# Linear attention with transposed projections woven into its loop, and an end without joins, in a hybrid decoder step on eight cores

## The chip, the cores and the metric

The kernel runs on the 8 cores of one Trainium2 chip, the same program on each with its own data; the cores do not talk to each other. The time is that of the slowest core, in microseconds (us), from device timestamps. A core has TensorE (PE, matrix products into PSUM, with a separate row for weight loads, PEld), VectorE (DVE), ScalarE (ACT), GpSimd (POOL, which here issues the weight DMAs and masks some keys) and SyncE (SP, which issues the other DMAs). Each runs its own instructions in order and waits on semaphores. In the profile PEclk is the granted TensorE clock as a share of full speed: 1.0 is 2.4 GHz, 0.5 is 1.2 GHz, and values between are a mix over the stretch.

## The reference, cut to what matters

```python
h = rmsnorm(x, g_norm1)
q, k, v, g, a_lr, glu_a, glu_b, gate_a, gate_b = split(h @ w_in)
log_a = log_sigmoid(a_lr @ w_a2 + b_a) / 16          # per head and key channel
o, s_new = gla_chunked(q / 16, k, v, log_a, s_gla)   # S_t = diag(a_t) S_{t-1} + k_t^T v_t ; o_t = q_t S_t
y_a = (rmsnorm(o, g_gla_norm) * silu(g)) @ w_o_gla
c = depthwise_conv31(glu_a * sigmoid(glu_b)) + b_dw
y_b = silu(layernorm(c)) @ w_pw2
x = x + (sigmoid(gate_a) * y_a + sigmoid(gate_b) * y_b) @ w_out
x = x + square(relu(rmsnorm(x, g_norm2) @ w_ff1)) @ w_ff2
y = rmsnorm(x, g_final)
```

The model width is 2048, with 4 heads of 256 key and 512 value channels and a hidden width of 8192. There are four prompts of 2048 tokens and 128 samples of 4 tokens that carry a state of 4 x 256 x 512 each. Two cores share a prompt: each computes 1024 rows, and one of them first needs the state that the other's rows leave. Every core also has 16 samples, 64 rows. So a core works on 1088 rows: eight blocks of 128 and one of 64 (block 8, the samples).

## The kernel before, in words

The program is a sequence of stages, each engine having one function per stage (`pe_prefix`, `pe_gla`, `pe_conv`, `pe_mix`, `pe_mlp`, and so on). Stages are separated by `barrier(k)`, where every engine but POOL drains and waits for the others. Within a stage the engines meet through counters (`Tally`): an instruction that finishes a named step raises one, and `wait_ge` waits for a named step. `Banks` plans, in the order of PE's program, which of the eight PSUM banks each group of products writes, and `free` waits until the bank's former content has been read.

Weights come as slabs of 2048 rows x 512 columns, cast from fp32 to bf16 by POOL's DMAs into two slots (`wslot`), in the order of the list `loads`. A slab is loaded when the slab before it in that slot has been used up. Two more slots hold the first head's slabs `qk` and `v`.

- **Opening** (`pe_prefix`). Eight blocks of the preceding 1024 rows are normalized (`act_rms_stat`, `scaled`), transposed on PE (`pe_block`) and copied out; then come the low-rank decay input (`lowrank`, which needs `walr`, 16 columns of w_in), keys with their decays, and from these the starting state `S_all` of each head. The core's own 1088 rows follow, as `hT`, with their low-rank product `malr`. PE waits for `walr` ahead of its first instruction.
- **Linear attention** (`pe_gla`). For each head: `proj_stream` computes q and k (512 columns) and v (512 columns) for the nine row blocks, with rows on partitions. The first head's stream runs ahead of all (`fill(288)`); for the others, four matmuls at a time are put between the steps of the head before (`fill(nf)`). `head_start` has the twelve gate groups (`gate`, Silu on ACT) with the decays of blocks 8 and 0 between them. The loop over eight blocks has per block: decay products in fp32 (`a1`, `a2`, `dec`), exponentials on ACT, scaled q and k on DVE (`a3`), their transposes (`a4`), scores (`a5`), the output `O`, the state update `upd`, the norm of the output and its transpose `on_t`. Two samples per block go with it: `inter` (the sample's query on its old state) and `supd` (its state update). A sample's state is loaded by SP into one of two buffers `S0`, cast to bf16 by ACT (`cast_s0`, into `S0b`), updated in place by DVE and stored by SP; SP waits for the store ahead of the buffer's next load.
- **Convolution** (`pe_conv`), then **mixing** (`pe_mix`): gates, w_o, layer norm, w_pw2.
- **Output projection, MLP and end** (`pe_mlp`). After `barrier(6)` SP loads all rows of x, and four slabs of w_out give 36 groups of 16 products, block 8 with 64 rows like the others. After `barrier(7)` the second norm runs block by block, with transposes and copies, and no other product. Then eight times: 24 groups with w_ff1, squared ReLU, and two halves of 36 groups with w_ff2 that DVE adds to x. After `barrier(8)` the last norm runs over nine blocks and SP stores them.

Of the kernel before, what the change touches and what calls it, by code (L numbers as in the profile page):

```python
# [30 lines left out]

def z_at(i):
    return [] if i == 2 else [4, 5] if i == 3 else [i + 2] if i + 2 < 16 else []

# [45 lines left out]
def build_program():  # L80
# [19 lines left out]
    vec_t = din("vec_t", [128, 48])  # L100
# [7 lines left out]
    consts = din("consts", [128, CW])  # L108

# [39 lines left out]
    eps_t = at("eps_t", AC + 10784, (1,), F32)  # L149
    one_t = at("one_t", AC + 10816, (1,), F32)  # L150
    vecT = at("vecT", AC + 10848, (48,), F32)
# [31 lines left out]
    wslot += several("wslot2", R2, 2, (16, 512), BF16)  # L183
# [8 lines left out]
    qk, vv = [], []  # L192
    for i, (o_qk, o_vv) in enumerate(((R3 + 4352, R3 + 13568), (R3 + 21760, AC + 14112))):
        qk.append(at("qk%d" % i, o_qk, (9, 512), BF16))
        vv.append(at("vv%d" % i, o_vv, (8, 512), BF16))
    vS = several("vS", R3 + 30976, 2, (512,), BF16)
    gdec = several("gdec", R3 + 33024, 2, (32,), F32)
    o_ss = several("o_ss", R3 + 33280, 4, (4,), F32)
    ATS = at("ATS", R3 + 33408, (128,), BF16)
    qkTS = at("qkTS", R3 + 33664, (4, 128), BF16)  # L200
    ge1 = at("ge1", R4, (256,), F32)
    gnla = at("gnla", R4 + 1024, (256,), F32)
    gerb = at("gerb", R4 + 2048, (256,), F32)
    geb = at("geb", R4 + 3072, (256,), F32)
    genb = at("genb", R4 + 4096, (256,), F32)
    qd = several("qd", R4 + 5120, 2, (256,), BF16)
    ki = several("ki", R4 + 6144, 2, (256,), BF16)
    kt = several("kt", R4 + 7168, 2, (256,), BF16)
    qkT = several("qkT", R4 + 8192, 2, (4, 128), BF16)
    AT = several("AT", R4 + 10240, 2, (128,), BF16)  # L210
    on = several("on", R4 + 10752, 2, (512,), BF16)
    Sbf = several("Sbf", R4 + 12800, 2, (2, 512), BF16)
    QmT = at("QmT", R4 + 16896, (2, 16, 64), BF16)
    Ktm = several("Ktm", R4 + 20992, 2, (256,), BF16)
    S0 = several("S0_", R4 + 22016, 2, (2, 512), F32)
    S0b = several("S0b", R4 + 30208, 2, (2, 512), BF16)
    ktS = at("ktS", R5 + 16384, (256,), BF16)
    junk2 = at("junk2", R5 + 16896, (512,), BF16)
    decS = at("decS", R5 + 17920, (32,), F32)
# [23 lines left out]
    x1 = several("x1_", R1, 4, (D,), F32) + several("x1_2", R2, 4, (D,), F32) + [at("x1_8", R3, (D,), F32)]  # L243
    hfT = at("hfT", R4, (16, NT), BF16)
    f_gb = at("f_gb", R3 + 8192, (D,), F32)
    f_h = several("f_h", R3 + 16384, 2, (D,), BF16)
    f_junk = at("f_junk", R3 + 24576, (D,), BF16)
    f_ss = several("f_ss", R3 + 28672, 4, (4,), F32)
    xs = several("xs", R3 + 28800, 2, (512,), F32)
    fT = at("fT", R5, (8, NT), BF16)  # L250
    y_gb = at("y_gb", R3 + 8192, (D,), F32)
    yo = [at("yo0", R3 + 16384, (D,), F32)] + several("yo_", R4, 3, (D,), F32)
    y_junk = at("y_junk", R3 + 24576, (D,), BF16)
    y_ss = several("y_ss", R3 + 28672, 4, (4,), F32)
# [30 lines left out]
    qm_ok = Tally(nc, "s_dve_qm")  # L285
    s0_ld = [Tally(nc, "s_ld_s0_%d" % i, 16) for i in range(2)]
    s0_st = [Tally(nc, "s_st_s0_%d" % i, 16) for i in range(2)]
# [22 lines left out]
    st_y = [Tally(nc, "s_st_y%d" % i, 16) for i in range(4)]  # L310
# [6 lines left out]
    for h in range(4):  # L317
        loads.append((("wv", h), [(w_in_v[:, :, C_V + h * 512:C_V + (h + 1) * 512], 0, 512)]))
    for h in range(4):
        loads.append((("qk", h), [(w_in_v[:, :, C_Q + h * 256:C_Q + (h + 1) * 256], 0, 256),  # L320
                                  (w_in_v[:, :, C_K + h * 256:C_K + (h + 1) * 256], 256, 256)]))
        loads.append((("v", h), [(w_in_v[:, :, C_V + h * 512:C_V + (h + 1) * 512], 0, 512)]))
        loads.append((("g", h), [(w_in_v[:, :, C_G + h * 512:C_G + (h + 1) * 512], 0, 512)]))
# [11 lines left out]
    for g in range(8):  # L335
        for half in range(2):
            c0 = g * 1024 + half * 512
            loads.append((("f1", g, half), [(w_ff1_v[:, :, c0:c0 + 512], 0, 512)]))
        for half in range(2):
            k0 = g * 8 + half * 4  # L340
            loads.append((("f2", g, half), [(w_ff2_v[:, k0:k0 + 4, :], -1, 0)]))
    slot_of = {}
    for i, (key, parts) in enumerate(loads):
        slot_of[key] = {("qk", 0): 2, ("v", 0): 3}.get(key, i % 2)
        for _ in parts:
            ld_w[slot_of[key]].plan(key)
# [4 lines left out]
    def slot4(key):  # L351
        return wslot[slot_of[key]].rearrange("p a b -> p (a b)").rearrange("p (a b) -> p a b", a=4)
# [48 lines left out]
    for i in range(3):  # L401
        ring(("malr", i), rdd)

    pn = [0]

# [5 lines left out]
    def qk_out(tb):  # L411
        return pja if tb % 2 else pjd

    def v_out(tb):
        return pjd if tb % 2 else pja

    def plan_proj(h):
        for tb in range(9):
            proj_bank(("qk", h, tb), qk_out(tb))
        for tb in range(9):  # L420
            proj_bank(("v", h, tb), v_out(tb))

# [4 lines left out]
    plan_proj(0)  # L427
    for h in range(4):
        for c in range(4):
            for t in range(3):  # L430
                proj_bank(("g", h, c, t), pja)
        if h:
            plan_one(("onT", h - 1, 8), T0, rdd)
        plan_one(("z", h, 8), 0, rda)
        plan_one(("b", h, 8), 1, rda)
        plan_one(("dec", h, 8), 0, rda)
        plan_one(("z", h, 0), 0, rda)
        plan_one(("qkT", h, 8), T0, rdd)
        plan_one(("b", h, 0), 1, rda)
        plan_one(("dec", h, 0), 0, rda)  # L440
        plan_one(("A", h, 8), 0, rdd)
        plan_one(("qkT", h, 0), T0, rdd)
        B.put(("OS", h), OS, mm, on_ok)
        plan_one(("A", h, 0), 0, rdd)
        if h < 3:
            plan_proj(h + 1)
        for tb in range(8):
            if tb < 7:
                plan_one(("z", h, tb + 1), 0, rda)
            B.put(("O", h, tb), 3, mm, on_ok)  # L450
# [12 lines left out]
            plan_one(("su", h, 2 * tb + 1, 0), 3, rdd)
            plan_one(("onT", h, tb), T0, rdd)
# [88 lines left out]
    for k in ("p", "f", "y"):  # L553
        ld_gb.plan(k)
# [1543 lines left out]
```

## Time and profile before

| | us |
|---|---|
| median of 3 runs | 3111.11 (3110.79 to 3116.47) |
| profiled execution | 3110.44 |
| its span on the slowest core (core 5) | 3108.6 |
| spans of the 8 cores | 3077.2 to 3108.6 |
| PE busy | 2803.8 (90%) |
| DVE, ACT, POOL busy | 1129.9, 738.6, 158.1 |

The profile is of one execution, on the slowest core. Busy time of PE counts a matmul from its start to its modelled end, and matmuls overlap, so a share of 90% says that PE had work in hand, not that it ran at its best rate. Where a stage is dense, its rate is seen from starts: how far apart sixteen matmuls begin and the next group begins.

### The profile page before, as it was taken

To read this page: it belongs to the slowest core of one execution; us is meant where nothing else is said; L and a number is where in the kernel's file an instruction comes from. 1 tells how busy PE (TensorE), PEld (TensorE's weight loads), DVE (VectorE), ACT (ScalarE), POOL (GpSimd) and SP (SyncE) were. 2 spreads that over 40 slices of the span, in tenths; PEclk is the share of its full clock that TensorE was granted. 3 is DMA by queue.
4 is the path that set the end of the run, shared out by engine and by line. 5 is a ranking of instruction groups with operands and counts; after the bars stand their busy time and mean duration, and the time that the engine had idled before them with its cause. 6 is when DMAs were issued, how large, how long until landed. Compare 5 with 4: busy or idle time off the path is not lost.

```text
span 3108.6 us, 46241 instructions; the slowest of 8 cores (3077.2 to 3108.6 us)
## 1 busy us (share of the span) xinstructions
PE 2803.8 (90%) x17092; PEld 1323.9 (43%) x17092; DVE 1129.9 (36%) x1871; ACT 738.6 (24%) x1393; POOL 158.1 (5%) x159
## 2 busy tenths in 40 slices
PE   2899998989986799978899999869999999999995
PEld 1344443434332355534344444334444444444442
DVE  2442152433424122203310222143553643644637
ACT  2441344434353111115431000041001001010012
POOL 0000010111111000000000000000000000000000
PEclk8999999999976899999999999979999999999998
DMA  9159156564564577753333445533343534435353
GB/s 217 28 127 150 21 156 144 134 162 112 157 121 149 133 143 142 142 118 55 55 55 59 77 80 133 107 54 55 55 81 61 77 65 72 69 68 82 55 82 129
DMA packets 225719, 309.50 MB, mean 100 GB/s; under 512 B 10864, under 2 KB 170096, under 8 KB 220673
## 3 DMA queue, kind: packets, MB, share of 16 engines
q0 software_dynamic: 163248, 163.65, 35.5%
q1 hardware_dynamic: 62255, 142.91, 15.1%
q8 instruction: 143, 2.34, 0.3%
q14 instruction: 73, 0.60, 0.1%
HBM read 398.62 MB, written 48.74 MB: 144 GB/s over the span
## 4 chain that ended last, share of the span: by engine, by line
PE 80%; DMA 10%; ACT 4%; issue 3%; DVE 2%; SPq 1%; DVEq 0%; ACTq 0%; POOL 0%; POOLq 0%
PE bank L645 62%; PE tbank L789 3%; PE bank L789 3%; DMA sg_s<-S 3%; DMA S<-sg_in 3%; PE bank L810 2%; PE tbank L810 2%; PE bank L972 2%; DMA wslot<-w_out 2%; DMA walr<-w_in 1%; PE bankOS L876 1%; ACT S0b L1303 1%; DMA wslot<-w_in 1%; ACT f_junk L1096 1%; PE bank L1004 0%
## 5 line engine op out<-in xcount | busy, mean ns | idle before, releaser
L645 PE MATMUL bank<-wslot,fT 128*128 128x512 bf16 (+1 forms) x2304 | 501.3, 379 | 0.0
L645 PE MATMUL bank<-hfT,wslot 128*128 128x512 bf16 (+1 forms) x3072 | 474.7, 318 | 0.8 <-ACT hfT L1121 0.8
L645 PE MATMUL bank<-hT,wslot 128*128 128x512 bf16 (+1 forms) x2560 | 470.8, 345 | 2.5 <-SPq L1993 2.5
L1860 DVE TENSOR_TENSOR x<-bank,x 128x512 f32<-128x512 f32 (+1 forms) x576 | 397.0, 691 | 100.4 <-DVE x L1860 71.1
L645 PEld LDWEIGHTS bank<-wslot,fT 128*128 128x128 bf16 (+1 forms) x2304 | 226.1, 99 | 271.6 <-issue 10.1
L645 PEld LDWEIGHTS bank<-hfT,wslot 128*128 128x128 bf16 x3072 | 230.9, 98 | 246.6 <-issue 5.7
L645 PEld LDWEIGHTS bank<-hT,wslot 128*128 128x128 bf16 x2560 | 218.2, 99 | 243.6 <-issue 11.6
L1441 ACT ACTIVATE xs<-bank 128x512 f32<-128x512 f32 (+1 forms) x192 | 83.9, 471 | 828.5 <-PE bank L645 828.4
L1847 DVE SCALAR_TENSOR_TENSOR fT<-bank,xs 128x512 bf16<-128x512 f32 (+1 forms) x192 | 97.0, 533 | 382.5 <-ACT xs L1441 382.5
L789 PE MATMUL bank<-wslot,hT 128*128 128x512 bf16 (+1 forms) x576 | 147.9, 391 | 0.9 <-DMA wslot<-w_in 0.9
L789 PE MATMUL tbank<-wslot,hT 128*128 128x512 bf16 (+1 forms) x576 | 148.3, 393 | 0.0
L645 PE MATMUL bank<-wslot,mixT 128*128 128x512 bf16 (+1 forms) x576 | 127.4, 383 | 16.7 <-DMA wslot<-w_out 14.7
L1696 DVE SCALAR_TENSOR_TENSOR S<-S,decS,bank 128x512 f32<-128x512 f32 x128 | 94.8, 746 | 90.0 <-PE bank L645 85.9
L645 PE MATMUL bank<-oT,wslot 128*128 128x512 bf16 (+1 forms) x768 | 118.9, 317 | 0.5 <-ACT mixT L1389 0.5
L645 PE MATMUL bank<-cb,wslot 128*128 128x512 bf16 (+1 forms) x768 | 118.6, 317 | 0.0
L1883 POOL DMA_DIRECT2D wslot<-w_in x46 | 52.9, 1153 | 1119.1 <-PE bank L645 491.3
L876 PE MATMUL bankOS<-S0b,QmT 128*64 128x512 bf16 x128 | 46.6, 451 | 67.0 <-ACT S0b L1303 67.0
L645 PEld LDWEIGHTS bank<-wslot,mixT 128*128 128x128 bf16 (+1 forms) x576 | 57.0, 100 | 86.8 <-issue 22.6
L1823 DVE TENSOR_TENSOR m<-bank,sgb 128x512 f32<-128x512 f32 (+1 forms) x48 | 25.6, 534 | 183.1 <-PE bank L645 183.1
L1303 ACT ACTIVATE S0b<-S 128x1024 bf16<-128x1024 f32 x64 | 67.4, 1053 | 77.3 <-DMA S<-sg_in 72.5
L645 PEld LDWEIGHTS bank<-oT,wslot 128*128 128x128 bf16 x768 | 58.0, 98 | 61.1 <-issue 0.7
L645 PEld LDWEIGHTS bank<-cb,wslot 128*128 128x128 bf16 x768 | 57.8, 98 | 60.4
(217 smaller groups left out, 2566.0 us busy)
## 6 DMA issues: line engine op xcount, KB each, us to landing
wslot<-w_ff POOLq DMA_DIRECT2D x32, 2048.0 KB, 15.4
wslot<-w_in POOLq DMA_DIRECT2D x22, 2048.0 KB, 19.6
S<-sg_in SPq DMA_DIRECT2D x64, 512.0 KB, 4.1
sg_s<-S SPq DMA_DIRECT2D x64, 512.0 KB, 3.2
u<-ub SPq DMA_DIRECT2D x256, 100.0 KB, 6.1
wslot<-w_in POOLq DMA_DIRECT2D x24, 1024.0 KB, 16.4
p_x<-x_pre SPq DMA_DIRECT2D x8, 1024.0 KB, 21.9
m_x<-x_main SPq DMA_DIRECT2D x8, 1024.0 KB, 11.0
```

The source lines that it names most:

```text
L645: ins = e.matmul(out, lhsT=l, rhs=r, start=(i == 0), stop=(i == n - 1))
L789: ins = e.matmul(fbank[B.of[key]][0:T, :], lhsT=hT[:, kc, tb * 128:tb * 128 + T], rhs=ws[:, kc, :], start=(kc == 0), stop=(kc == 15))
L810: ins = e.matmul(fbank[B.of[key]][:, 0:n], lhsT=ws[:, kc, c * 128:(c + 1) * 128], rhs=hT[:, kc, c0:c0 + n], start=(kc == 0), stop=(kc == 15))
L876: ins = e.matmul(bankOS[0:64, :], lhsT=QmT[:, dc, s, :], rhs=S0b[s % 2][:, dc, :], start=False, stop=(s == 15 and dc == 1))
L972: ins = e.matmul(bk[32 * j:32 * j + 32, :], lhsT=lhsT, rhs=u4[cc % 2][:, j, c0:c0 + 512], start=(k == 0), stop=(k == 7))
L1096: e.activation(out=junk[0:T, :], in_=x[0:T, :], func=AF.Square, accum_out=s[0:T, 0:1]).then_inc(ss_a.sem, 1)
L1303: e.activation(out=S0b[s % 2], in_=S0[s % 2], func=AF.Copy).then_inc(s0_bf.sem, 1)
L1441: e.activation(out=xs[i % 2][:, 0:n], in_=pbank[B.of[key]][:, 0:n], func=AF.Copy).then_inc(xs_ok.sem, 1)
L1696: e.scalar_tensor_tensor(out=S0[s % 2][:, dc, :], in0=S0[s % 2][:, dc, :], scalar=decS[:, dc * 16 + s:dc * 16 + s + 1], in1=pbank[B.of[key ...
L1847: e.scalar_tensor_tensor(out=fT[:, j, c0:c0 + n], in0=pbank[B.of[key]][:, 0:n], scalar=0.0, in1=xs[i % 2][:, 0:n], op0=ALU.max, op1=ALU.mu ...
L1860: e.tensor_tensor(out=x1[tb][0:T, cg * 512:(cg + 1) * 512], in0=pbank[B.of[key]][0:T, :], in1=x1[tb][0:T, cg * 512:(cg + 1) * 512], op=ALU ...
L1883: e.dma_start(out=dst, in_=src).then_inc(ld_w[slot_of[key]].sem, 16)
```

## The change

It has many parts, all in this one edit.

- **Opening.** `walr` is handed in as a contiguous table `walr_t`, and PE waits for it only ahead of `lowrank`. POOL holds the first key slab until the third row block of x has landed, SP holds row blocks 4 to 7 until that slab has landed, and POOL holds the second key slab until row block 6 has landed. `malr` moves ahead of the last two state products; `barrier(2)` goes. The first head's `qk` slab has a third slot.
- **Attention.** q and k are computed transposed (channels on partitions) in pieces of 384, 384 and 320 rows; the decay is summed along the row axis by a scan on DVE with resets, instead of by fp32 products on PE; k for the state update is turned back by three transposes per piece. The next head's steps are a list with weights (`STEPS`), cut into nine parts per block (`CHUNK`). For the last head the list holds eight of its own gate groups. Four of a head's 16 samples move into the head's start (heads 0 to 2); the rest are spread as one or two per block. A sample's query product has the state as the stationary operand and four columns to move. There are four state buffers, and the cast runs two samples ahead.
- **POOL order.** The slabs of the next heads are issued between masked keys; the first two `glu` slabs are issued after all masked keys of the last head.
- **Output projection to end.** `barrier(6)`, `(7)` and `(8)` go. Rows of x are loaded during the mixing. Statistics, scaling and transposes of the second norm stand between the groups of the last w_out slab and the first w_ff1 groups. The last w_ff2 half has its own home in SBUF, and the last two halves are summed in PSUM (eight products per group) block by block, with the final norm and the store of each block beside the next block's products. Block 8's 64 sample rows are held as two column halves on 128 partitions, and `side_by_side` computes both halves in the two column halves of PE.

```diff
+TQ = ((0, 384), (384, 384), (768, 320))
+UNIT = [(dc, t) for t in range(3) for dc in range(2)]
+POINTS = (1, 1, 1, 1, 1, 1, 1, 2)
...
+    for u, (dc, t) in enumerate(UNIT):
+        n = TQ[t][1]
+        out.append((("z", h, u), 0, 4.8 * n / 512))
+        out.extend((("q", h, u), kc, n / 512) for kc in range(16))
+        if u:
+            turn(u - 1)
+        out.extend((("k", h, u), kc, n / 512) for kc in range(16))
+    for tb in range(9):
+        out.extend((("v", h, tb), kc, 1.0) for kc in range(16))
...
+def gates_at_start(h):
+    return [(c, t) for t in range(3 if h < 3 else 1) for c in range(4)]
...
+def samples_at(h, tb):
+    if h == 3:
+        return [2 * tb, 2 * tb + 1]
+    first = 4 + 3 * (tb // 2) + 2 * (tb % 2)
+    return [first] if tb % 2 else [first, first + 1]
...
 def pe_prefix(e):
         e.wait_ge(*ld_c.end())
-        e.wait_ge(*ld_walr.end())
...
+        def sample(h, s, dc):
+            if dc == 0:
+                if s == 0:
+                    e.wait_ge(*on_ok.at(("intra", h)))
+                e.wait_ge(*s0_bf.at(h * 16 + s))
+                for b in range(4):
+                    for d in range(2):
+                        ins = e.matmul(bankOS[:, b * 64 + 4 * s:b * 64 + 4 * s + 4], lhsT=S0b[s % 2][:, d, b * 128:(b + 1) * 128],
+                                       rhs=qdT[h % 2][:, d, 1024 + 4 * s:1028 + 4 * s], start=(d == 0), stop=(d == 1))
+                ins.then_inc(mm.sem, 1)
+                e.wait_ge(*ktm_ok.at((h, s)))
+            key = ("su", h, s, dc)
...
+                upd(h, tb, 0)
+                fill(1)
+                upd(h, tb, 1)
+                fill(2)
+                sample(h, ss[0], 0)
+                fill(3)
+                sample(h, ss[0], 1)
...
+        def side_by_side(key, pairs):
+            free(e, key)
+            bk = pbank[B.of[key]]
+            n = len(pairs)
+            for i, (l, left, right) in enumerate(pairs):
+                e.matmul(bk[0:64, :], lhsT=l, rhs=left, start=(i == 0), stop=(i == n - 1))
+                ins = e.matmul(bk[64:128, :], lhsT=l, rhs=right, start=(i == 0), stop=(i == n - 1))
+            ins.then_inc(mm.sem, 1)
...
+                if cg == 3:
+                    if tb == 5:
+                        pair_sum("f", 0)
+                    for b in TURN_OUT.get(tb, ()):
+                        turn(b)
...
+            for tb in range(8):
+                ss = samples_at(h, tb)
+                ev(0)
+                norm(h, tb)
+                ev(1)
+                ev(2)
                 if tb < 7:
+                    state_bf(h, tb + 1)
+                ev(3)
+                cast(h * 16 + ss[0] + 2)
...
+            elif key == ("wk", 0):
+                e.wait_ge(*ld_xp[2].at(0))
+            elif key == ("wk", 1):
+                e.wait_ge(*ld_xp[6].at(0))
...
+        e.dma_start(out=walr.rearrange("p a b -> p (a b)"), in_=walr_t).then_inc(ld_walr.sem, 16)
+        for key in (("wk", 0), ("wk", 1), ("wv", 0), ("wv", 1), ("qk", 0), ("wv", 2), ("wv", 3), ("v", 0), ("g", 0), ("qk", 1)):
+            load(key)
...
+        for i in range(64):
+            h, s = i // 16, i % 16
+            e.wait_ge(*rdd.at(("su", h, s, 1)))
+            e.dma_start(out=sg_s[s, h].rearrange("(dc p) v -> p dc v", p=128), in_=s0buf(i)).then_inc(s0_st[i % 4].sem, 16)
+            if 4 <= i + 3 < 64:
+                e.wait_ge(*s0_st[(i - 1) % 4].at(i - 1))
+                state_in(i + 3)
...
+        for tb in (4, 5, 6, 7):
+            rows_in(tb)
+        e.dma_start(out=pair, in_=pair_in).then_inc(ld_pair.sem, 16)
+        e.wait_ge(*mm.at(("gb", 3, 3, 2)))
+        for tb in (0, 1, 2, 3):
+            rows_in(tb)
```

## Rows read from the trace of the kernel before

**Rows 1.** Busy time of each engine by stage, with granted clock and DMA.

```profile
core 5: us, PE busy (x) PEld busy (x) DVE busy (x) ACT busy (x) POOL busy (x), PEclk, DMA share, GB/s
0.00:60.30 60.30, 7.54 (x64) 6.43 (x65) 13.90 (x15) 15.04 (x21) 3.79 (x7) 0.93 0.98 232
...
277.70:340.30 62.60, 62.58 (x288) 28.24 (x288) 7.98 (x10) 4.78 (x8) 0.00 (x0) 1.00 0.74 109
340.30:382.00 41.70, 38.95 (x228) 18.62 (x227) 3.53 (x12) 22.43 (x35) 0.00 (x0) 0.92 0.00 1
382.00:511.90 129.90, 116.77 (x535) 50.63 (x534) 62.52 (x108) 50.58 (x106) 16.94 (x18) 0.93 0.59 150
...
854.50:897.00 42.50, 39.73 (x232) 18.78 (x231) 4.60 (x14) 23.53 (x39) 2.54 (x3) 0.92 0.50 87
897.00:1013.00 116.00, 76.08 (x247) 32.80 (x246) 53.53 (x99) 47.70 (x102) 17.93 (x18) 0.61 0.58 150
...
1911.40:2055.50 144.10, 127.38 (x576) 56.98 (x576) 25.62 (x39) 0.00 (x0) 4.56 (x4) 0.95 0.60 128
2055.50:2100.80 45.30, 18.77 (x145) 12.81 (x146) 28.50 (x28) 32.42 (x55) 1.14 (x1) 0.54 0.31 47
2100.80:3075.00 974.20, 974.16 (x5376) 456.44 (x5376) 492.65 (x767) 83.93 (x192) 28.00 (x30) 1.00 0.42 66
3075.00:3108.60 33.60, 0.00 (x0) 0.00 (x0) 21.13 (x10) 21.61 (x36) 0.00 (x0) 0.57 0.78 297
```

**Rows 2.** List of waits: who waited for whom, total us, times, longest.

```profile
ACT S0b L1303 <- DMA S<-sg_in: 72.5, 19, 8.7
...
PE bankOS L876 <- ACT S0b L1303: 67.0, 24, 8.2
...
PE tbank L688 <- DMA walr<-w_in: 45.0, 1, 45.0
...
PE bank L645 <- DMA wslot<-w_out: 14.7, 1, 14.7
```

**Rows 3.** Timeline of PE: start us, us from first start to last end, instruction.

```profile
124.19 1.12 PE L645 MATMUL bank<-alrp,w_a2b 17*128 17x512 f32 x2
125.25 0.40 PE L721 MATMUL tbank<-ident_b,kdT 128*128 128x128 bf16 x4
...
372.30 0.63 PE L810 MATMUL bank<-hT,wslot 128*128 128x64 bf16 x16
372.77 3.62 PE L810 MATMUL tbank<-hT,wslot 128*128 128x512 bf16 x16
...
1069.32 3.64 PE L972 MATMUL bank<-u,dg 128*32 128x512 bf16 x64
1072.79 0.48 PE L976 MATMUL bank<-u,dg 128*32 128x64 bf16 x32
```

**Rows 4.** Timeline of all engines at the start: the first row block scaled.

```profile
15.97 2.35 DVE L1491 SCALAR_TENSOR_TENSOR hn<-p_x,p_ss,n_gb 128x2048 bf16<-128x2048 f32 x1 [4.22 <-ACT p_ss L1100]
```

**Rows 5.** Groups by line and shape: busy us, mean ns, idle before.

```profile
L1441 ACT ACTIVATE xs<-bank 128x512 f32<-128x512 f32 x128 | 76.4, 597 | 828.4 <-PE bank L645 828.4
...
L1290 ACT ACT_TABLE_LOAD x20 | 25.7, 1283 | 21.9 <-PE bank L810 21.7
```

**Rows 6.** Chain of work that ended last: start us, us, what.

```profile
940.61 4.56 DMA sg_s<-S
945.23 3.98 DMA S<-sg_in
949.35 1.06 ACT S0b L1303
...
1019.00 13.44 DMA sct<-sc_in
...
3088.72 5.51 DMA y_main<-yo
```

More of the change, by code:

```diff
@@ L873, in inter @@
-        def inter(h, s):
-            e.wait_ge(*s0_bf.at((h, s)))
-            for dc in range(2):
-                ins = e.matmul(bankOS[0:64, :], lhsT=QmT[:, dc, s, :], rhs=S0b[s % 2][:, dc, :], start=False,
-                               stop=(s == 15 and dc == 1))
-            ins.then_inc(mm.sem, 1)
-        def supd(h, s, dc):
-            key = ("su", h, s, dc)
-            free(e, key)
-            group(e, key, pbank[B.of[key]], [(Ktm[s % 2][0:64, dc * 128:(dc + 1) * 128], vS[h % 2][0:64, :])])
@@ new lines, in act_mlp @@
+        stat(5)
+        stat(6)
+        kept(4)
+        stat(7)
+        kept(5)
+        stat(0)
+        kept(8)
+        kept(6)
+        stat(1)
+        kept(7)
+        stat(2)
+        kept(0)
+        stat(3)
+        for i in range(len(F1_ALL)):
+            copied(i)
+            if i in TURN_F1:
+                kept(TURN_F1[i])
+        e.wait_ge(*rdd.at(("f2p", 7, 1, 1)))
+        pair_square("y", 1, y_junk[:, 0:1024])
+        for b in range(8):
+            e.wait_ge(*rdd.at(("f2", 7, 1, b, 3)))
@@ new lines, in dve_mlp @@
+        for i in range(2):
+            e.memset(pss[i], 0.0).then_inc(pss_z.sem, 1)
+        for cg in range(3):
+            if cg == 1:
+                add_pair(0)
+            for tb in OUT_TB:
+                add(tb, cg)
+        add_pair(1)
+        add(4, 3)
+        add(5, 3)
+        e.wait_ge(*ld_gb.at("f"))
+        scaled(4)
+        add(6, 3)
+        scaled(8)
+        add(7, 3)
+        scaled(5)
+        kept(4)
+        add(0, 3)
+        kept(5)
+        scaled(6)
+        add(1, 3)
@@ L1862, in dve_mlp @@
[L1862 to L1880 removed]
+                        add2(g, half, tb, cg)
@@ new lines, in dve_mlp, with load @@
+                for q in range(2):
+                    add2_pair(g, half, q)
+        for q in range(2):
+            add2_pair(7, 1, q)
+        e.wait_ge(*ld_gy.end())
+        for tb in range(8):
+            add2(7, 1, tb, 0)
+            add2(7, 1, tb, 1)
+            if tb == 1:
+                final(8)
+                final(0)
+            elif tb > 1:
+                final(tb - 1)
+            add2(7, 1, tb, 2)
+            add2(7, 1, tb, 3)
+        final(7)
+    def pool_program(e):
+        def load(key):
+            parts = dict(loads)[key]
+            if key == ("qk", 0):
+                e.wait_ge(*mm.at(("pK", 15)))
+                e.wait_ge(*tail_ok.at(0))
+            elif key == ("wk", 0):
+                e.wait_ge(*ld_xp[2].at(0))
+            elif key == ("wk", 1):
+                e.wait_ge(*ld_xp[6].at(0))
+            elif older[key] is not None:
+                last = last_group(older[key])
+                e.wait_ge(*(pj if last[0] in ("k", "v", "g") else mm).at(last))
@@ L1911, in sp_program @@
+        for key in [k for k, _ in loads if k[0] not in ("wk", "wv", "qk", "v", "g")]:
+            if key == ("f1", 1, 0):
+                e.wait_ge(*mm.at(("fT", 3, 1)))
+                e.wait_ge(*h_ok.at(("f", 3)))
+                e.dma_start(out=slot4(("f2", 7, 1)), in_=w_ff2_v[:, 60:64, :]).then_inc(ld_f2z.sem, 16)
+            load(key)
     def sp_program(e):
```

1600 lines of the change are left out of this document (935 added, 665 removed).

## The prediction

> **What bounds the kernel now.** I read the table of busy time by stage first. TensorE (PE) is busy for nearly the whole of most stages, so what counts is how many matmul slots each stage has and where PE stands still. In [rows 1] the reader should see four kinds of stretch. The MLP (2100.8 to 3075) is dense at full clock. The linear attention (277.7 to 1013) takes 735.3 us: a stream of 62.6, four head starts of about 42 and loops of 129.9 (first) to 116.0 (last); its loops run at a mean clock of 0.93, the last at 0.61, mostly the lower level of 1.2 GHz. The opening (0 to 60.3) has 7.5 us of PE work. The joins, 2055.5 to 2100.8 and 3075 to 3108.6, have 18.8 and 0.
>
> The list of waits then says why [rows 2]. In the attention loops PE waits 67.0 us for the cast S0b of a sample's state, and the cast 72.5 us for the state's load. At the start PE waits 45.0 us for the low-rank weight walr, and in the output projection 14.7 us for a w_out slab.
>
> For prices I take one full matmul (512 columns) from the MLP: 4352 of them and 1024 of 64 columns in 974.2 us [rows 1]. Sixteen of 64 columns go from 372.30 to 372.77, 0.47 us [rows 3], so the 1024 are 30 us and a full one is (974.2 - 30) / 4352 = 0.217 us. An fp32 matmul of 512 columns takes 1.06 us (124.19 to 125.25) and a transpose at most 0.40 / 4 = 0.1, nearer 0.06 [rows 3].
>
> **The change part by part.** Everything is summed against the profiled execution: 3110.4 us, of which 3108.6 is the span. The median of the runs shown is 3111.1, 0.02% more.
>
> *Opening.* walr now comes as one contiguous table, is waited for only ahead of its own product, and the weight loads are held behind the rows of x. The first row block is normalized by 18.3 us (15.97 + 2.35) [rows 4]. In the kernel before, PE waits 45.0 us for walr [rows 2], and 15.3 us pass from there to the low-rank product at 60.3, where the next stage of [rows 1] is cut. ScalarE (ACT) and VectorE (DVE) set that stretch, four blocks of statistic and scaling, and they set it again; so the product starts near 33.5 and what follows shifts by 27 us. Another 1 us goes with the join ahead of the attention. Bounds: 18 if the held-back first weight slab lands late, 33 if the blocks go faster. I take 28.
>
> *Attention, stream for head 0.* Queries and keys come out transposed, in pieces of 384, 384 and 320 columns. Per head: q and k 2 x 2176 x 16 / 512 = 136 full slots, 29.5 us; v 144 slots, 31.2; decay z 4.25 x 1.06 = 4.5; 18 transposes 1: 66 us against 62.6. Per unit PE has about 6 us of work. The chain beside it is five ACT passes and a scan, a subtraction and three products on DVE over 384 columns; at 0.60 us per 512 columns on ACT [rows 5] and 0.64 per DVE operation in the MLP (492.65 / 767 [rows 1]), scaled to 384, my estimate is 2.3 + 2.4, with hand-overs some 5 us, so PE leads.
>
> *Head starts (heads 0 to 2).* Twelve gate groups, 4 x 1088 x 16 / 512 = 136 slots or 29.5 us, plus four samples now placed here. A sample is two state updates (0.43) and eight matmuls of four columns in place of two of 512. No row has that form; bounds are 0.03 (the 64-column cadence [rows 3]) and 0.22 each. I take 0.06, near the narrow row: 0.9 us per sample. With scores and a short stall 35.5 against 41.7 [rows 1].
>
> *Loops of heads 0 to 2.* Fill 66 us; per block of 128 rows five full slots, scores and a transpose, 1.4, times 8 = 11; twelve samples, 11: 88 to 89 us of PE against 129.9. Gone from PE per block are the fp32 decay products, the q/k transposes and half the samples' products. What stays as stall is the state ring. It has four buffers instead of two. One round is store 4.56, load 3.98, cast 1.06, 9.7 us [rows 6]; the cast for sample i+4 stands in ACT's queue where sample i+2 is handled, so it has about two sample periods, 15 us. But the same bytes now move in less time: DMA share 0.59 over 130 us [rows 1] becomes 0.7 to 0.8 over 95, so some loads come late. A late load stalls ACT in order, behind it the norm, the state copy and the evacuations, and PE waits for those. I take 7 us of stall per loop: 96. Bounds: 90 (all hidden) and 115 (the old 17 us per head, 67.0 / 4, stays and clock is lost after each wait).
>
> *Head 3.* Start with four gate groups 11 us; loop of eight blocks with two samples each and eight gate groups between: PE 6.7 us per block at full clock. ACT has a norm, a state copy, two casts and a gate, by 1.06 per cast [rows 6] and 0.60 per 512 columns [rows 5] an estimate of 5.5, plus two table loads of 1.28 [rows 5] per gate, since Silu and Exp alternate: 8 to 8.5 per block. With a mixed clock I take 9.5 x 8 = 76, together 87 against 42.5 + 116.0. Bounds 70 and 116 (all at 1.2 GHz). The Trainium skill (ScalarE: Activation LUTs, What ACT_TABLE_LOAD costs) puts a switch at 2.66 us with its drain; sixteen switches would then be 22 us more on ACT. The trace has 1.28 per load, which decides here.
>
> Attention: 66 + 3 x (35.5 + 96) + 87 = 547.5 against 735.3: minus 188 (bounds 150 and 225).
>
> *Into the convolution.* The first two glu slabs are now behind the last head's sixteen masked keys in the POOL queue, so they are issued some 7 us before the attention ends and move while the final stores and the history load sct run; sct took 13.44 us without them [rows 6]. Plus 8 us (0 to 15). The convolution itself and the first half of the mixing are unchanged.
>
> *Output projection and second norm.* Rows of x are loaded during the mixing, so the 14.7 us for w_out [rows 2] and most of the join go. PE: 4 x 8 x 16 = 512 slots, 111 us; paired sample rows 32 slots, 7; transposes 136 x 0.055 = 7.5; first wait 1.5; stalls 3: 130 against 144.1 + 45.3. The norm of each block is hidden behind three later products of 3.5 us; its chain is add 0.7, statistic 2.7, scaling 2.4, in all 5.8 of 10.4. If that cover failed for one block it would cost its excess, a few us. Minus 59 (48 to 62).
>
> *Paired rows in the MLP.* 64 sample rows cost 16 full slots per half-group, 256 in all, 55.6 us; side by side in the two column halves of PE they should take half. The nearest row is the convolution's taps: 64 matmuls in 32-column groups go from 1069.32 to 1072.79, 0.054 each, four at a time [rows 3]. Minus 28 (0 if pairs do not overlap). The Trainium skill (TensorEngine Tiling (Array Packing), Key Properties and Restrictions) says that changing the tiling mode drains the array and that column tiling loses fast weight load, which speaks against short bursts of pairs. The taps' row shows no gap at the switch, but each burst there is 64 long, here 16. Were every switch 0.15 us (a group's duration of 3.62 less 16 slots), some 36 switches would be 5 us.
>
> *End.* Stage 3075 to 3108.6: nine blocks of ACT (21.6 / 9 = 2.4) and DVE (2.35), then a store of 5.51 [rows 1, 6]. Eight blocks now run beside products; behind the last matmul stay one add 0.9, statistic 2.7, scaling 2.4, issue 0.4, store 5.5: 12 us. Minus 21.5 (18 to 23).
>
> Sum: -28 - 188 + 8 - 59 - 28 - 21.5 = -316.5; 3110.4 - 316.5 = 2794 us, the prediction.
>
> **Rivals.** (1) The attention loop trades the state wait for a chain wait: ACT and DVE serve projections, norms and casts in one order, and with two projection banks each late evacuation stops PE. For it: the wait for S0b passes through ACT today [rows 2]. Against: in the first old loop ACT was busy 50.6 and DVE 62.5 of 129.9 us [rows 1]; with the new passes added and decay passes removed I estimate 57 and 63 of 95, not full. At the loops' upper bound, 115, and 104 for head 3, between my value and its bound, the stage is 66 + 3 x 150.5 + 104 = 621.5: 2868 us. (2) The pairs do not do what they say, the two halves run one behind the other: 28 + 7 us come back, 2829. For it: no row with 64 columns; against: the taps. (3) Everything is covered: loops at 90, head 3 at 70, glu slabs hidden: 2751. (4) Slower than before, one mechanism: the state ring saturates. 316 us over 64 samples is 4.9 us, on a period of about 8 (131.5 / 16). It decides when su to cast exceeds two periods of 13, 26 us; measured 9.7. DMA would have to be 2.7 times slower.
>
> **How the numbers follow.** My case (2755 to 2845) 0.58, rival 1 0.20, rival 2 0.12, rival 3 0.08, rival 4 0.02. A measurement of this kernel tells about 0.2% from no change. Faster 0.975, same 0.005, slower 0.02. The range leaves out the far ends of rivals 1 and 3: attention term 150 to 225 and the opening and glu terms give 2735 to 2865.
>
> **What the profile after would show.** PE's first transpose near 19 and the low-rank product near 33 us; attention about 548 us long with waits for S0b below 30 in total; loops of heads 0 to 2 near 96 with a clock of 0.95 or more; pairs of sixteen in 1.75 us; the first MLP product within 5 us of the last output product but for transposes; an end of 12 us. It is wrong if PE's waits in the loops sum to over 25 us per head, if the last head stays at 1.2 GHz, or if pairs take 3.5 us.

## The result and the profile after

The changed kernel takes 2920.11, 2923.31 and 2934.82 us; two further executions (2986.11 and 3232.05 us), in which one die ran at a lower clock, are left out, as such executions are from all ratios here. Against 3110.95 us before, the ratio is 0.9405, 95% interval 0.9369 to 0.9442. The kernel is faster, but by some 185 us (190 between the profiled executions) where 316 were forecast, and outside the range.

First the busy time by stage of the kernel after, cut at the events of [rows 1] where they still exist; the columns are start:end, length, then each engine's busy time (instructions), PE's granted clock, DMA share and GB/s.

```profile
0.00:35.90 35.90, 7.46 (x64) 6.54 (x65) 13.80 (x15) 14.93 (x21) 2.05 (x6) 1.00 0.86 204
35.90:253.50 217.60, 197.70 (x1025) 90.78 (x1025) 88.97 (x106) 94.94 (x148) 9.14 (x8) 0.95 0.71 142
253.50:321.10 67.60, 67.60 (x367) 35.32 (x366) 20.68 (x36) 20.34 (x51) 1.14 (x1) 1.00 0.24 36
321.10:355.60 34.50, 34.50 (x243) 20.62 (x242) 6.91 (x11) 12.79 (x19) 5.95 (x6) 1.00 0.77 142
355.60:475.50 119.90, 100.23 (x573) 48.24 (x570) 59.10 (x100) 50.02 (x104) 13.37 (x14) 0.91 0.60 147
475.50:515.40 39.90, 37.10 (x251) 22.20 (x250) 8.11 (x16) 14.34 (x22) 6.02 (x6) 0.96 0.77 153
515.40:636.70 121.30, 98.36 (x573) 47.96 (x570) 59.31 (x100) 50.18 (x104) 13.37 (x14) 0.92 0.58 143
636.70:676.60 39.90, 37.10 (x251) 22.21 (x250) 8.21 (x16) 14.34 (x22) 6.01 (x6) 0.96 0.78 162
676.60:797.10 120.50, 100.15 (x573) 48.47 (x572) 59.01 (x100) 50.30 (x104) 15.20 (x16) 0.92 0.59 146
797.10:908.90 111.80, 76.44 (x455) 38.46 (x454) 46.70 (x80) 61.20 (x89) 16.27 (x17) 0.79 0.51 144
908.90:951.20 42.30, 2.75 (x12) 2.62 (x13) 3.42 (x10) 0.57 (x2) 1.15 (x1) 0.50 1.07 182
951.20:1831.30 880.10, 826.55 (x6847) 410.98 (x6846) 191.64 (x423) 192.42 (x360) 34.24 (x30) 0.98 0.55 101
1831.30:2908.20 1076.90, 1072.63 (x6092) 505.01 (x6092) 510.84 (x760) 134.96 (x275) 32.55 (x34) 1.00 0.45 79
2908.20:2918.60 10.40, 0.00 (x0) 0.00 (x0) 3.19 (x3) 2.50 (x4) 0.00 (x0) 0.74 0.49 202
```

Set against the kernel before, cut at the same events, the spans (3108.6 and 2918.6 us) differ by 190:

| stage | before | after | change | forecast |
|---|---|---|---|---|
| opening, to the low-rank product | 60.3 | 35.9 | -24.4 | -28 |
| prefix, to the attention | 217.4 | 217.6 | +0.2 | 0 |
| attention, to the last head's end | 736.9 | 655.4 | -81.5 | -188 |
| into the convolution | 19.1 | 42.3 | +23.2 | +8 |
| convolution and mixing | 877.7 | 880.1 | +2.4 | 0 |
| output projection, norm, MLP | 1163.6 | 1076.9 | -86.7 | -59 - 28 |
| end, last matmul to the last instruction | 33.6 | 10.4 | -23.2 | -21.5 |

So 106 of the missing 126 us are in the attention and 15 at its end. Within the attention the stream (67.6) is as forecast; the first start takes 34.5 us and the other two 39.9 (forecast 35.5), the loops 119.9, 121.3 and 120.5 (forecast 96), the last head 111.8 (forecast 87). In a loop PE is busy for only 98 to 100 of 120 to 121 us, at a mean clock of 0.91 to 0.92.

The list of waits of the attention after names the culprit: ACT's cast S0b, waiting for the load of a sample's state (total us, times, longest). The three S0b rows of ACT are together 116.3 us, where [rows 2] had 72.5. The prediction's "waits for S0b below 30 in total" fails for these and holds for PE's own wait for S0b (67.0 us in [rows 2], now 3.6): lateness reaches PE under other names now, as waits for tA and for the updates of S0p and S0z.

```profile
ACT S0b L1547 <- DMA S0q<-sg_in: 52.8, 9, 13.3
ACT S0b L1547 <- DMA S0p<-sg_in: 50.6, 6, 12.6
ACT S0b L1547 <- DMA S0z<-sg_in: 12.9, 3, 6.1
PE bank L823 <- ACT tA L1456: 29.3, 6, 9.6
PE bank L823 <- DVE S0p L2007: 12.8, 5, 4.0
PE bank L823 <- DVE S0z L2007: 12.2, 4, 4.8
PE bankOS L1051 <- ACT S0b L1547: 3.6, 1, 3.6
```

The timeline of one such wait, in head 0's loop (start, length, instruction, in brackets the idle time before it and what ended it):

```profile
365.87 0.37 SPq L2370 DMA_DIRECT2D sg_s<-S0p  x1
366.33 0.76 SPq L2359 DMA_DIRECT2D S0q<-sg_in  x1
369.81 0.37 SPq L2370 DMA_DIRECT2D sg_s<-S0p  x1
375.27 0.38 SPq L2359 DMA_DIRECT2D S0p<-sg_in  x1
...
378.26 1.06 ACT L1547 ACTIVATE S0b<-S0q 128x1024 bf16<-128x1024 f32 x1 [11.92 <-DMA S0q<-sg_in]
379.23 0.47 ACT L1456 ACTIVATE tA<-bank 128x384 f32<-128x384 f32 x1
...
379.84 0.37 PE L823 MATMUL bank<-qdT,kiT 128*128 128x128 bf16 x2 [8.18 <-ACT tA L1456]
```

The load of a state into S0q is issued at 366.33, directly behind a store. ACT reaches its cast at the same moment and stands there for 11.92 us. Behind the cast in ACT's order is the decay's first pass tA, which frees the bank that PE's scores need, so PE stands 8.18 us: a late state stops projections and scores that have nothing to do with it.

### The profile page after: what moved, and what is told of

Same layout as the page of the kernel before. It is cut to its first block, busy times and chain, and to the rows that moved or that the text cites. A ratio compares the mean times of both kernels' runs of the same rounds, so it can differ in the third digit from the quotient of the medians.

```text
span 2918.6 us, 45974 instructions; the slowest of 8 cores (2894.6 to 2918.6 us)
## 1 busy us (share of the span) xinstructions
PE 2658.6 (91%) x17308; PEld 1299.4 (45%) x17308; DVE 1079.9 (37%) x1775; ACT 713.8 (24%) x1325; POOL 156.4 (5%) x159
## 4 chain that ended last, share of the span: by engine, by line
PE 82%; DMA 7%; ACT 4%; issue 3%; DVE 2%; SPq 1%; DVEq 0%; ACTq 0%; POOLq 0%
PE bank L823 64%; PE tbank L1010 2%; PE bank L1010 2%; DMA S0q<-sg_in 2%; PE tbank L999 2%; PE bank L1139 2%; PE bank L978 2%; PE bank L999 2%; PE tbank L978 2%; PE bank L1241 1%; DMA S0p<-sg_in 1%; DMA sct<-sc_in 1%; DMA p_x<-x_pre 1%; DMA m_x<-x_main 1%; DMA wslot<-w_in 1%
## 5 line engine op out<-in xcount | busy, mean ns | idle before, releaser
L823 PE MATMUL bank<-wslot,fT 128*128 128x512 bf16 x1920 | 422.0, 379 | 0.0
L2196 DVE TENSOR_TENSOR x<-bank,x 128x512 f32<-128x512 f32 x480 | 330.2, 691 | 92.8 <-DVE x L2196 49.9
L823 PEld LDWEIGHTS bank<-wslot,fT 128*128 128x128 bf16 x1920 | 186.9, 98 | 225.9 <-issue 3.3
L823 PE MATMUL bank<-wslot,mixT 128*128 128x512 bf16 x512 | 113.4, 383 | 2.4 <-DVE pss L2222 2.4
L823 PE MATMUL bank<-vS,Ktm 64*128 64x512 bf16 x128 | 53.0, 414 | 37.9 <-DVE S0p L2007 12.8
L2306 POOL TENSOR_SCALAR Ktm<-kt,cst 64x256 bf16<-64x256 bf16 x64 | 58.6, 918 | 403.4 <-PE bank L823 401.0
L823 PEld LDWEIGHTS bank<-wslot,mixT 128*128 128x128 bf16 x512 | 50.1, 99 | 63.0 <-issue 5.4
L2299 POOL DMA_DIRECT2D wslot<-w_ff x31 | 29.5, 952 | 895.4 <-PE bank L823 461.1
L1010 PE MATMUL tbank<-hT,wslot 128*128 128x384 bf16 (+1 forms) x384 | 75.3, 345 | 0.0
L978 PE MATMUL tbank<-hT,wslot 128*128 128x384 bf16 (+1 forms) x384 | 74.9, 337 | 0.0
```

The lines of the kernel that those rows point to most:

```text
L823: ins = e.matmul(out, lhsT=l, rhs=r, start=(i == 0), stop=(i == n - 1))
L978: ins = e.matmul(fbank[B.of[key]][:, 0:n], lhsT=slot(("qk", h))[:, i, w0:w0 + 128], rhs=hT[:, i, c0:c0 + n], start=(i == 0), stop=(i == 15))
L1010: ins = e.matmul(fbank[B.of[key]][:, 0:n], lhsT=slot(("g", h))[:, i, c * 128:(c + 1) * 128], rhs=hT[:, i, c0:c0 + n], start=(i == 0), stop ...
L2196: e.tensor_tensor(out=x1[tb][:, cg * 512:(cg + 1) * 512], in0=pbank[B.of[key]], in1=x1[tb][:, cg * 512:(cg + 1) * 512], op=ALU.add).then_i ...
L2299: e.dma_start(out=dst, in_=src).then_inc(ld_w[slot_of[key]].sem, 16)
L2306: e.tensor_scalar(out=Ktm[s % 2][0:64, :], in0=kt[h % 2][0:64, 8, :], scalar1=cst[0:64, K_RM + s:K_RM + s + 1], scalar2=None, op0=ALU.mult ...
```

## The experiments

Theory A: a state's load has one sample period or less between its issue and its cast, and ACT, which works in order, stops at every late one. Rival B: the chain of projections through ACT and DVE limits the loop (rival 1 of the prediction). Beside them, C and D ask where the 23 us ahead of the convolution come from, E and F what makes the later starts longer.

**A later cast (e1).** SP issues load i+3 behind sample i's store; ACT casts state i+2 where sample i is handled. The edit casts state i+1 there.

```diff
                 ev(2)
+                if len(ss) > 1:
+                    cast(h * 16 + ss[0] + 1)
                 if tb < 7:
                     state_bf(h, tb + 1)
                 ev(3)
-                cast(h * 16 + ss[0] + 2)
                 ev(4)
                 ev(5)
-                if len(ss) > 1:
-                    cast(h * 16 + ss[1] + 2)
+                cast(h * 16 + ss[-1] + 1)
```

(In the starts likewise: the cast of state s + 1 where sample s is handled.)

> One edit: the cast of sample i+1 (not i+2) now stands in ScalarE's queue where sample i is handled, so a state's load has about two sample periods (some 15 us) between its issue and its cast instead of one (some 8 us). Theory A (the load's lead is too short, ScalarE stops in order at the cast): ScalarE's waits for S0p, S0q and S0z in the attention, 116 us in the changed kernel, fall below 30; the loops of heads 0 to 2 fall from 126.5 to about 104 and head 3's from 92 to about 85; the run from 2920 to about 2845 (2830 to 2865). Rival B (the chain of projections through ScalarE and VectorE limits the loop, the state wait only fills slack): loops stay above 118, the run above 2890.

2848.47 and 2853.45 us, ratio to before 0.9180 (0.9158 to 0.9202): 72 us less than the changed kernel. The waits of the cast, and its first loop and last head by engine:

```profile
ACT S0b L1547 <- DMA S0p<-sg_in: 3.9, 4, 1.7
ACT S0b L1547 <- DMA S0q<-sg_in: 2.5, 2, 1.4
ACT S0b L1547 <- DMA S0z<-sg_in: 0.9, 1, 0.9
```

```profile
355.80:459.00 103.20, 96.38 (x574) 47.59 (x572) 59.12 (x100) 49.24 (x103) 13.38 (x14) 0.95 0.67 168
459.00:498.80 39.80, 37.00 (x251) 22.18 (x250) 8.12 (x16) 15.28 (x23) 6.02 (x6) 0.96 0.75 161
745.80:838.20 92.40, 72.44 (x455) 36.23 (x454) 46.85 (x80) 62.44 (x90) 16.27 (x17) 0.83 0.59 168
```

The waits fall from 116.3 to 7.3 us, the loop to 103.2 and the last head to 92.4. PE's waits for tA, S0p and S0z, 54.3 us in the changed kernel, are 3.4 here; its wait for the cast itself rises from 3.6 to 12.1. ACT and DVE are as busy as before (49 and 59 us), so their chain passes in 103 us once the states are there: rival B falls. The same load is issued at the same time, 366.50 against 366.33; the cast now comes at 379.89 and waits for nothing. The expectation cut the stages later (in the changed kernel at 355.5 to 482 and 816 to 908); by its cuts the first loop went from 126.5 to 109.9, where 104 was expected, and the last head from 92.0 to 73.5, where 85 was.

**Thin weight slabs (e2).** Leaves out fifteen of sixteen row groups of the slabs that move in the loops.

> Leaves out 15 of 16 row groups of each weight slab that is loaded for heads 1 to 3 (queries and keys, values, gates); the products run on old contents. So the state loads have the DMA engines nearly to themselves. Theory A with contention: state loads land in about 4 to 5 us throughout, none in over 8; ScalarE's waits for states fall from 116 to below 40, loops to about 106, the run to about 2855. Theory A without contention (store and load in series are too long for one sample period even undisturbed): waits stay above 80, loops above 118. Rival B: loops above 118 with the waits gone.

2877.42 and 2871.50 us, ratio 0.9255 (0.9233 to 0.9278). First loop and last head:

```profile
355.60:462.40 106.80, 96.53 (x573) 47.57 (x570) 59.26 (x100) 50.10 (x104) 12.16 (x14) 0.95 0.44 126
755.60:866.60 111.00, 75.95 (x456) 38.66 (x455) 46.73 (x80) 61.19 (x89) 16.32 (x17) 0.79 0.51 146
```

A split answer. The run gains some 46 us and the first loop 13, so the slabs make loads late there. The last head, beside which no slab moves until its final steps, gains nothing (111.0), and 88.5 us of the cast's waits stay (41.6 + 28.5 + 18.4). So both expectations were half right: the lead is too short by itself, and slabs lengthen the loads on top.

**Thin states (e3).** Leaves out seven eighths of all state stores and of nearly all state loads.

> Leaves out seven eighths of every sample state's store and of every load but six (64 of 512 columns are moved); all instructions and waits stay. Theory A: the state ring is out of the way, ScalarE's waits for states are near 0 and the loops show their floor: PE's own work, 104 us busy at a mean clock of 0.92, so some 96 to 102 us; the run about 2835. Rival B: loops stay above 115 with VectorE's and ScalarE's hand-overs as PE's releasers.

2867.87 and 2864.08 us, ratio 0.9228 (0.9206 to 0.9250). This missed: 67.7 us of the cast's waits stay, and the loops take 115.3, 109.6 and 105.1 us. One load of 64 KB:

```profile
366.11 0.43 SPq L2360 DMA_DIRECT2D S0q<-sg_in  x1
...
375.42 1.06 ACT L1547 ACTIVATE S0b<-S0q 128x1024 bf16<-128x1024 f32 x1 [9.45 <-DMA S0q<-sg_in]
```

It took 9.2 us to land while the slab's packets took 84.3% of the DMA engines' time: an eighth of the bytes did not bring it in time. Fewer bytes did help in all, by some 55 us (the waits fall from 116.3 to 67.7), but less than a later use of whole states in e1. Since loads are still late here, the run can't tell the loops' floor; later ones do.

**The history copy behind (e4).** Ahead of the convolution, SP issues a copy of 3.3 MB from memory to memory, then the two history loads sct that PE waits for.

```diff
-        e.dma_start(out=sc_s[:, 0:26, :], in_=sc_in[:, 4:30, :]).then_inc(st_sc.sem, 16)
         hist(0)
         hist(1)
+        e.wait_ge(*mm.at(("hist", 0)))
+        e.dma_start(out=sc_s[:, 0:26, :], in_=sc_in[:, 4:30, :]).then_inc(st_sc.sem, 16)
```

> One edit: the 3.3 MB copy of convolution history from memory to memory is issued after the first history tile has been used, not ahead of the two history loads sct. Theory C (the copy and the two glu slabs together delay sct, which took 28 us): sct lands in 12 to 16 us, PE's first convolution product comes 12 us sooner, the run is 10 to 14 us faster (2906 to 2910). Rival D (the late glu slabs alone hold sct or are needed themselves): less than 5 us.

2899.05 to 2901.52 us (three executions), ratio 0.9339 (0.9316 to 0.9361): 20 us, where 10 to 14 were expected. PE's wait in the changed kernel, then in this one:

```profile
PE bank L1158 <- DMA sct<-sc_in: 39.5, 1, 39.5
```

```profile
PE bank L1158 <- DMA sct<-sc_in: 17.6, 1, 17.6
```

sct lands in 9.7 us instead of 28.9 although the glu slabs still move: the copy was the larger part of what it stood behind. The stretch goes from 42.3 to 20.2 us. Rival D falls.

**Both (e5).**

> The later cast and the later history copy together. Theories A and C say that the two losses are separate: 2920 - 72 - 20 = 2828 us (2820 to 2838). If the later cast only shifted the collision into the end of the attention, the sum falls short: above 2840.

2827.17 to 2832.60 us in four executions, ratio 0.9122 (0.9104 to 0.9140). The two add up; they are separate losses.

**The start reordered (e6).** On top of both.

```diff
                 if n == 0:
                     if h:
                         square_sum(h - 1)
-                    scores(h, 8)
-                if n == 1:
-                    scores(h, 0)
-                if n == 2:
-                    intra(h)
+                if n == 1:
+                    scores(h, 8)
+                if n == 2:
+                    scores(h, 0)
+                    intra(h)
```

> Both edits, and at the start of heads 1 to 3 the scores of the sample rows go behind the second gate group instead of the first (and the first block's scores behind the third), so that the bank which the previous head's root is read from need not be free at once. Theory E (at each start PE stands 2.8 us for the root rS and then runs a gate group at 1.2 GHz, 4.46 instead of 2.77 us; this is why starts take 39.9 us where 35.5 was predicted): starts of heads 1 and 2 fall to about 36, the run by 9 to 14 us against both edits alone, to about 2817. Rival F (the longer start is PE's own work): less than 4 us.

2811.63 to 2812.79 us, ratio 0.9063 (0.9042 to 0.9083): 18 us less than e5, where 9 to 14 were expected; with e7, the best of the study, 108 us under the changed kernel. First loop, second head's start, second loop, last head:

```profile
356.20:455.20 99.00, 91.93 (x573) 46.17 (x570) 58.96 (x100) 49.23 (x103) 13.37 (x14) 1.00 0.74 177
455.20:490.80 35.60, 35.40 (x251) 21.60 (x250) 8.12 (x16) 15.27 (x23) 6.02 (x6) 1.00 0.88 175
490.80:592.00 101.20, 93.67 (x573) 46.59 (x570) 58.97 (x100) 49.27 (x103) 13.37 (x14) 0.98 0.71 172
728.50:816.70 88.20, 70.45 (x456) 35.93 (x455) 46.88 (x80) 62.29 (x90) 16.27 (x17) 0.86 0.61 177
```

The start falls from 39.9 to 35.6: theory E. The first loop, now at the full clock, is 2.9 us shorter than in e5 (101.9 at a clock of 0.97), although only the start ahead of it was edited; why the clock granted there rose was not tried.

**History loads ahead of the join (e7), and the first glu slab early (e8).** Each on top of the one before.

> As the run before, and the first two history loads are issued ahead of the waits for the last state stores and of the join, their buffers zeroed right after the last head's norm. Theory G (behind the last sample's product 10 us pass on the stores and then 9.7 on sct, one after the other): they overlap, the first convolution product comes 8 to 10 us sooner, the run is about 2808. Rival H (the first glu slab is what is late): no change.

2810.52 to 2816.46 us, ratio 0.9066 (0.9045 to 0.9086): no change, as rival H has it. PE's last releaser ahead of the convolution shows why; it is now the first glu slab:

```profile
841.70 1.09 PE L1158 MATMUL bank<-cst,sct 128*128 128x128 f32 x4 [18.74 <-DMA wslot<-w_in]
```

> As the run before, and the first glu slab is issued after the last head's fourth masked keys instead of after its sixteenth; its slot is free by then. It now moves in the last head's steps, beside the state loads. Expected by theory A (with two sample periods of lead the ring bears a slab): the last head grows by no more than 2 us and the start of the convolution loses 0 to 5: 2804 to 2808. Rival (a slab beside the ring costs as it did in the loops): the last head grows by 10 us or more.

2812.84 to 2817.21 us, ratio 0.9071 (0.9050 to 0.9091): no change in sum, and the rival's reason. Last head and the stretch behind it:

```profile
729.90:829.50 99.60, 73.09 (x456) 36.27 (x455) 46.77 (x80) 62.52 (x90) 17.41 (x18) 0.80 0.75 181
829.50:844.90 15.40, 2.67 (x12) 2.52 (x13) 3.52 (x10) 0.57 (x2) 0.00 (x0) 0.50 1.19 205
```

The convolution starts 6 us sooner, but the last head, with a sample every 88 / 16 = 5.5 us, pays 11: there two periods are not enough to bear a slab. Theory A's forecast for this run was wrong.

**The load ahead of the store.** On SP, load i+3 is put ahead of the wait for sample i's update: on the changed kernel alone (e9), on e6 (e10), on e8 (e11). Loads 50 and 51, the first into two new buffers, keep their place.

```diff
+            if 4 <= i + 3 < 64 and i + 3 not in (50, 51):
+                e.wait_ge(*s0_st[(i - 1) % 4].at(i - 1))
+                state_in(i + 3)
             e.wait_ge(*rdd.at(("su", h, s, 1)))
             e.dma_start(out=sg_s[s, h].rearrange("(dc p) v -> p dc v", p=128), in_=s0buf(i)).then_inc(s0_st[i % 4].sem, 16)
-            if 4 <= i + 3 < 64:
+            if i + 3 in (50, 51):
                 e.wait_ge(*s0_st[(i - 1) % 4].at(i - 1))
                 state_in(i + 3)
```

> On the changed kernel alone, casts where they were: on SP the load of state i+3 is put ahead of the store of sample i instead of behind it, so it waits for the landing of store i-1 and no longer for sample i's update as well. The load is issued a few us after sample i-1's store, some 2 to 4 us sooner than sample i's. Theory A (what counts is the time between a load's issue and its cast, by whatever edit): a part of the 72 us comes back, 20 to 45: 2875 to 2900. If only the cast's place in ScalarE's queue mattered, nothing: above 2912.

2889.60 to 2902.47 us, ratio 0.9287 (0.9210 to 0.9364): 18 to 33 us, near the 20 to 45 of theory A. The cast's waits fall to 57.1 us (38.4 + 9.8 + 8.9); most of the gain is in the last head, 102.2 us instead of 111.8, while the first loop takes 117.7.

> The load ahead of the store on top of the later cast, the later history copy and the reordered start. Theory A: with two sample periods of lead no cast waits for a load any more, so more lead is worth nothing: within 5 us of 2812. Rival (the ring still limits): below 2800.

2824.39 to 2827.71 us, ratio 0.9065 (0.8994 to 0.9136): 13 us slower than e6, which neither expectation had. (The kernel before scattered from 3102.64 to 3132.52 us in the round of e9 to e12, so the ratio can't show it; e12, measured beside e10, took 2815.48 and 2812.87 us.) The loops are as in e6 (first 100.5), the last head takes 104.8 us instead of 88.2. SP's queue there:

```profile
800.66 0.42 SPq L2375 DMA_DIRECT2D sg_s<-S0p  x1
805.62 0.37 SPq L2358 DMA_DIRECT2D S0p<-sg_in  x1
806.07 0.42 SPq L2375 DMA_DIRECT2D sg_s<-S0z  x1
```

Each store is issued only when the one before it has landed, one every 5.4 us, where e6 issues them in pairs, mostly 1.5 us apart. What the order gives the load it takes from the store, and the next load waits for that store to land.

> The early first glu slab and the early history loads, now with the load ahead of the store too. In the run with the early slab the last head took 99.5 us from its first gate group to the square sum of its samples, 11 more than without, and the convolution started 14.7 instead of 20.7 us after that. Theory A: the 11 us are states late behind the slab, more lead takes most of them back: the last head in 92 or less, the run near 2803. Rival (the slab takes bandwidth that no lead gives back): above 2809.

2828.14 to 2830.59 us, ratio 0.9075 (0.9018 to 0.9133): some 14 us worse than e8, and the last head takes 116.5 us; the store order of e10 is the likely reason. Expected was a gain; this missed.

**Thin slabs on e6 (e12).** Leaves out what e2 left out.

> The weight slabs of heads 1 to 3 cut to one row group in sixteen (contents left out), on top of the later cast, the later history copy and the reordered start. Thin slabs alone were worth 46 us on the changed kernel. Theory A (slabs cost only by making loads later than the one sample period they had): with two periods nothing is left for them to cost, loops of 99 to 101 us as with whole slabs, the run within 5 us of 2812. Rival (slabs cost in another way too): 2795 or less.

2815.48 and 2812.87 us, ratio 0.9027 (0.8931 to 0.9124). The first two loops:

```profile
356.20:455.30 99.10, 92.04 (x574) 46.22 (x572) 58.97 (x100) 49.02 (x103) 12.14 (x14) 1.00 0.45 138
490.80:592.00 101.20, 93.67 (x573) 46.58 (x570) 59.03 (x100) 49.07 (x103) 12.13 (x14) 0.98 0.47 135
```

99.1 and 101.2 us with a DMA share of 0.45, 99.0 and 101.2 with 0.74. In the loops, whole slabs cost nothing once the loads have their lead. Taking the slabs away was worth 46 us on the changed kernel and nothing here.

## Why the prediction was wrong

**The step that failed** is the ring's lead: "the cast for sample i+4 stands in ACT's queue where sample i+2 is handled, so it has about two sample periods, 15 us". The cast's place was right. The load's was not: I counted from when its buffer comes free and left out the queue in which it stands. On SP, load i+4 is behind the wait for sample i+1's update and behind that sample's store, so it has one period of some 8 us, and where two samples share a block only their distance in it. The same sentence's price, 9.7 us for a round [rows 6] (its three parts add up to 9.6), was one undisturbed round; later in the same chain a store took 9.13 and a load 5.85, and in the changed kernel a single load beside a slab took 11.9. "Some loads come late" and a stall of 7 us per loop were therefore far too small: the three loops came out 73.7 us over the forecast and the last head 24.8. The later cast alone (e1) took 72 us off the run; with the starts mended too (e6) the loops take 99.0 to 101.2 and the last head 88.2, against 96 and 87.

The prediction's own signs of being wrong did not catch this: PE stood idle 19.7 to 22.9 us per loop, under the 25 named.

**Rival 1** had the consequence, PE stopped by late evacuations, but not the mechanism: with the states in time, ACT and DVE pass the same work in 103 us (e1). Its 115 and 104 were still below the 120.5 and 111.8 measured, and the range ended there. **Rival 2** fell with the pairs (below), **rivals 3 and 4** with loops of 120 us and a run that is faster.

**Loops, PE's own work.** In the one loop at full clock PE was busy 91.9 us and idle 7.1 (e6); I had 88 to 89 and 7. So some 3 us per loop were PE work that I mis-sized. In the changed kernel the same work kept PE busy 100.2 us at a clock of 0.91: of the 20.9 us between the two, 8.3 are the lower clock and 12.6 standing still. The prediction had the clock only in its upper bound.

**Starts.** 34.5 for the first, as forecast, but 39.9 for the next two: "a short stall" was a wait of 2.8 us for the root rS and then a gate group of 4.46 us instead of 2.77, at the lower clock. e6 takes it out: 35.6.

**Into the convolution.** +23.2 instead of +8. The slabs were seen, and that sct would move beside them; the 3.3 MB copy ahead of sct in the same queue was not priced, since 13.44 us [rows 6] contained it already. With slabs beside it the two together made 28.9. e4 shows the copy's part.

**Opening.** -24.4 instead of -28. The first transpose came at 18.52 us, but the four blocks then took 17.4 us to the low-rank product where I carried over 15.3.

**Output projection, norm and MLP.** -86.7 against -59 - 28. Between the last group of output products and the first MLP product, at 1958.64, stand only the sixteen transposes that start at 1957.75. The pairs overlap; one burst on PE (two halves each, then the next full product):

```profile
1860.58 0.40 PE L1241 MATMUL bank<-wslot,mixT 128*64 128x512 bf16 x1
1860.58 0.40 PE L1242 MATMUL bank<-wslot,mixT 128*64 128x512 bf16 x1
...
1863.84 0.38 PE L1242 MATMUL bank<-wslot,mixT 128*64 128x512 bf16 x1
1864.15 2.12 PE L823 MATMUL bank<-wslot,mixT 128*128 128x512 bf16 x9
```

Sixteen pairs take 3.57 us, 0.223 each, a full slot's 0.217. My list of what would show had 1.75 us for sixteen matmuls, eight pairs; that agrees. The step back to full products takes 0.31 instead of 0.21 us: 0.1 per switch where I had considered 0.15. The Trainium skill (TensorEngine Tiling (Array Packing), Key Properties) names a drain for a change of mode. No more than that 0.1 us shows of it at this step.

**End.** 10.4 us from the last matmul, where 12 were forecast.

**Table loads.** With two loads of 1.28 us per gate I had 87 us for the last head; e6 measured 88.2. ACT is busy only 62.3 us of it, so that total alone could hide a dearer switch. The rows of ACT in e6 decide: wherever it waits for nothing, 1.31 to 1.38 us pass from the end of one pass to the start of the next, the load included.

```profile
782.14 0.20 ACT L1526 ACTIVATE o_ss<-o_ss 128x1 f32<-128x1 f32 x1
782.36 1.28 ACT L1511 ACT_TABLE_LOAD   x1
783.66 0.44 ACT L1511 ACTIVATE oT<-bank 128x320 bf16<-128x320 f32 x1
```

The Trainium skill (ScalarE: Activation LUTs, What ACT_TABLE_LOAD costs) has 2.66 us per switch with its drain. The trace shows half of that here.

Do these terms account for the time? With the losses of lead, start and copy taken out, e6 stands against my 2794: its loops of 99.0, 101.2 and 100.7 are together 13 us over the forecast, the opening 4, and the remaining terms cancel to within 2 us; measured are 2812.

## What to carry to other kernels

The lead of a prefetch runs from where the load stands in its queue, behind everything ahead of it there, to where its first use stands in the user's queue; the number of buffers only bounds it. Count both ends in units of the loop, at the closest spacing that the loop has, and price the transfer beside whatever else moves then. Where an engine works in order, put the use of a transfer as late as its reader allows: here that cost PE 12.1 us of waits for the cast instead of 3.6, and was worth 72 us in all.

## What the runs showed of the hardware

- A load of 64 KB took 9.2 us beside a weight slab, where the median of its kind was 2.8; whole states of 512 KB, in the changed kernel, landed in a median of 4.7 to 5.5. The Trainium skill (DMA: Bandwidth & Descriptors, Issuing engines are not separate DMA queues) says that transfers from all issuing engines interleave on the same DMA engines; the trace agrees, the slab came from POOL's queue and the state from SP's.
- The same removal, slabs, was worth 46 us with one period of lead and nothing with more: in the loops contention cost time only through lateness. In the last head, with 5.5 us between samples, a slab still cost 11 us with two periods (e8).
- Eight matmuls of four columns take 0.34 us, 0.04 each, nearly the lower of my two bounds.
